# Spreading the next head's transposes over twelve turns, and dividing the sums from a raw copy

### Which function is being tuned?

```python
hn = rms_norm(x, g_mix) * (1.0 + sc1) + sh1
mq, mk, mv, fq, fk, fv, f_logit = jnp.split(hn @ w_in, offs, axis=-1)
# 8 MoBA heads: q, k normed and rotated; each query keeps its top-3 past blocks of 256 keys and its own block
# 8 FoX heads: q, k normed; bias of cumulative log forget gates
s = einsum('bhqd,bhsd->bhqs', q, k) * dh ** -0.5      # + bias or block mask, causal
p = softmax(s)
o = einsum('bhqs,bhsd->bhqd', p, v)                   # dh = 64, T = 2048, 16 heads in all
x = x + gt1 * (o @ w_out)
# then norm, up-projection, causal conv of width 3, SwiGLU, down-projection, residual
```

### What does the change do?

The 32 tiles of the next head (16 of queries, 16 of keys) are transposed two or three to a turn in twelve turns of the head. They still form four groups of eight in bank 7; a group's first tile waits until the group before it has been copied out, and its last tile releases the copy. The groups end in turns 2, 7, 11 and 15. A closed sum (128 x 4 x 65, float32) is copied raw from bank 6 into one of two new buffers; this copy releases the bank, and reciprocal and multiply read the copy. A new semaphore `on_sb` counts the multiplies, and the waits of the output transposes and of the buffers go by it; the third load of up-projection weights, which reuses the buffers' space, waits for the last multiply.

```diff
+    o_raw = [sb(t2_o + 8192 + 1040 * q_, 260, F32).rearrange("p (q d) -> p q d", q=4) for q_ in range(2)]
...
-    TJ = {}
-    for hg in range(15):
-        for grp in range(4):
-            TJ[SLOTS * hg + (3, 5, 8, 13)[grp]] = (hg + 1, grp)
+    T_TURNS = [(0, 0, 3), (1, 3, 6), (2, 6, 8), (4, 8, 11), (6, 11, 14), (7, 14, 16),
+               (9, 16, 19), (10, 19, 22), (11, 22, 24), (13, 24, 26), (14, 26, 29), (15, 29, 32)]
+    TJ = {SLOTS * hg + q_: (hg + 1, t0, t1) for hg in range(15) for (q_, t0, t1) in T_TURNS}
...
-    t_before = {n: sum(1 for n_ in TJ if n_ < n) + 4 for n in TJ}
...
-        def qk_transposes(hg, grp):
+        def qk_transposes(hg, t0, t1):
...
-            for s_ in range(8):
-                last = e.transpose(out=pbank_bf(7)[0:W, s_ * 128:(s_ + 1) * 128],
-                                   in_=src[:, (grp % 2) * 8 + s_, h, 0:W], identity=ident_b)
-            last.then_inc(qk_ps, 1)
+            for t_ in range(t0, t1):
+                last = e.transpose(out=pbank_bf(7)[0:W, (t_ % 8) * 128:(t_ % 8 + 1) * 128],
+                                   in_=(QS, KS)[t_ // 16][:, t_ % 16, h, 0:W], identity=ident_b)
+            return last
...
             if n in TJ:
-                e.wait_ge(qk_sb, t_before[n])
-                qk_transposes(*TJ[n])
+                hg, t0, t1 = TJ[n]
...
+                if t0 % 8 == 0:
+                    e.wait_ge(qk_sb, 4 * hg + t0 // 8)
+                last = qk_transposes(hg, t0, t1)
+                if t1 % 8 == 0:
+                    last.then_inc(qk_ps, 1)
...
                 if k >= 2:
-                    e.wait_ge(o_sb, k - 1)
-                e.reciprocal(out=rden[k % 2], in_=ob[:, :, 64]).then_inc(den_sb, 1)
+                    e.wait_ge(on_sb, k - 1)
+
+                raw = o_raw[k % 2]
+                e.tensor_copy(out=raw, in_=ob).then_inc(o_sb, 1)
+                e.wait_ge(o_sb, k + 1)
+                e.reciprocal(out=rden[k % 2], in_=raw[:, :, 64]).then_inc(den_sb, 1)
                 e.wait_ge(den_sb, k + 1)
...
-                tt(oN[p_ % 2][:, 4 * c:4 * c + 4, (hg % 2) * 64:(hg % 2) * 64 + 64], ob[:, :, 0:64],
-                   rden[k % 2].unsqueeze(2).to_broadcast([128, 4, 64]), ALU.mult).then_inc(o_sb, 1)
-            if n in TJ:
-                qk_evict(*TJ[n])
+                tt(oN[p_ % 2][:, 4 * c:4 * c + 4, (hg % 2) * 64:(hg % 2) * 64 + 64], raw[:, :, 0:64],
+                   rden[k % 2].unsqueeze(2).to_broadcast([128, 4, 64]), ALU.mult).then_inc(on_sb, 1)
+            if n in TJ and TJ[n][2] % 8 == 0:
+                qk_evict(TJ[n][0], TJ[n][2] // 8 - 1)
```

More of the change, by code:

```diff
@@ L374, in build_program @@
     s_ps, p_sb, pv_ps = S("s_ps"), S("p_sb"), S("pv_ps")
-    den_sb, o_sb = S("den_sb"), S("o_sb")
+    o_sb, den_sb, on_sb = S("o_sb"), S("den_sb"), S("on_sb")
     oT_in = [[S(f"oT_in{q_}{c}") for c in range(4)] for q_ in range(2)]
@@ L413, in sync_program @@
             for c in range(4):
-                e.wait_ge(o_sb, 4 * (2 * pr + 1) + c + 1)
+                e.wait_ge(on_sb, 4 * (2 * pr + 1) + c + 1)
                 e.dma_start_transpose(out=oT[:, pr, c * 512:(c + 1) * 512].rearrange("p (i t) -> p i t", i=4),
@@ L571, in pool_program @@
         for m in range(3):
+            if m == 2:
+                e.wait_ge(on_sb, 64)
             e.dma_start(out=wupb[m], in_=wup_v[:, m]).then_inc(wup_in[m], 16)
@@ L690, in pe_program @@
                     e.wait_ge(qk_sb, grp)
-                qk_transposes(0, grp)
+                qk_transposes(0, 8 * grp, 8 * grp + 8).then_inc(qk_ps, 1)
             elif it[0] == "G1":
@@ L741, in pe_program @@
             if n in TJ:
-                e.wait_ge(qk_sb, t_before[n])
-                qk_transposes(*TJ[n])
+                hg, t0, t1 = TJ[n]
+                if hg == 8 and t0 == 0:
+                    e.wait_ge(gain_sb, 32)
+                    e.wait_ge(pads, 14)
+                    e.wait_ge(cum_sb, 27)
+                if t0 % 8 == 0:
[3 more added lines that the diff above has]
+                    last.then_inc(qk_ps, 1)
             m = n - LOOK
```

### What does the profiler show before the change?

One profiled execution on the slowest core, in us unless ns is written; L12 is line 12 of the kernel. 1 busy time (PEld: TensorE's weight loads), 2 busy tenths in 40 slices (PEclk: granted clock), 3 DMA queues, 4 the chain that ended last, 5 costly groups with the idle time before them and its releaser, 6 DMA issues.

```text
span 1087.6 us, 21755 instructions; the slowest of 8 cores (1077.9 to 1087.6 us)
## 1 busy us (share of the span) xinstructions
PE 1001.7 (92%) x7574; PEld 543.2 (50%) x7648; DVE 633.9 (58%) x969; ACT 566.3 (52%) x762; POOL 242.9 (22%) x288
## 2 busy tenths in 40 slices
PE   0489999989899999989999989999999999999998
PEld 0445555434567666766655534444444444444443
DVE  1457434577453233232245669995797649875985
ACT  3367334444799999998944534440354104521430
POOL 1123456523100000240000024440133203320330
PEclk9899999999899999998999989999999999999999
DMA  9956438312011010378500024321142203320316
GB/s 239 291 146 160 78 57 139 52 28 40 2 22 21 17 17 17 94 151 196 156 6 2 1 60 97 77 39 20 39 116 40 39 1 80 77 39 1 78 69 241
DMA packets 35081, 82.75 MB, mean 76 GB/s; under 512 B 19488, under 2 KB 19488, under 8 KB 32544
## 3 DMA queue, kind: packets, MB, share of 16 engines
q1 hardware_dynamic: 29648, 55.13, 17.5%
q0 software_dynamic: 5328, 26.23, 14.8%
HBM read 94.99 MB, written 8.39 MB: 95 GB/s over the span
## 4 chain that ended last, share of the span: by engine, by line
PE 76%; DVE 9%; issue 7%; DMA 4%; ACT 3%; SPq 0%; DVEq 0%; ACTq 0%
PE psum L589 65%; PE psum L758 7%; DVE arena L1217 5%; DMA arena<-w_ada 4%; DVE arena L959 2%; PE psum L612 2%; PE psum L633 1%; PE psum L802 1%; ACT arena L914 1%; ACT arena L855 1%; ACT arena L882 1%; DVE arena L1164 0%; DVE arena L1208 0%; DVE arena L1036 0%; PE psum L700 0%
## 5 line engine op out<-in xcount | busy, mean ns | idle before, releaser
L589 PE MATMUL psum<-arena 128*128 128x512 bf16 (+11 forms) x4566 | 892.6, 343 | 64.0 <-DVE arena L1008 41.7
L589 PEld LDWEIGHTS psum<-arena 128*128 128x128 bf16 (+3 forms) x4640 | 390.5, 99 | 460.7 <-issue 86.5
L914 ACT ACTIVATE arena<-psum 128x1024 bf16<-128x1024 f32 x272 | 252.5, 1075 | 11.4 <-PE psum L589 9.6
L1217 DVE SCALAR_TENSOR_TENSOR arena<-psum,arena 128x1023 f32<-128x1023 f32 (+1 forms) x176 | 224.6, 1280 | 32.7 <-ACT arena L951 22.6
L959 DVE TENSOR_TENSOR arena<-psum,arena 128x1024 f32<-128x1024 f32 (+7 forms) x254 | 174.2, 701 | 111.4 <-PE psum L589 94.6
L583 POOL TENSOR_TENSOR arena<-arena 128x1024 bf16<-128x1024 f32 x44 | 108.0, 2454 | 449.1 <-ACT arena L917 238.8
L951 ACT ACTIVATE arena<-psum,arena 128x1024 f32<-128x1024 f32 x88 | 105.8, 1202 | 84.8 <-PE psum L589 69.9
L758 PEld LDWEIGHTS psum<-arena 128*128 128x128 bf16 x2176 | 98.1, 98 | 53.5 <-issue 18.9
L758 PE MATMUL psum<-arena 128*128 128x65 bf16 x2176 | 112.2, 195 | 10.4 <-DVE arena L959 6.8
L950 ACT ACTIVATE arena<-psum 128x2 f32<-128x2 f32 x44 | 7.5, 171 | 185.0 <-PE psum L589 179.6
L1164 DVE RECIPROCAL arena<-psum 128x4 f32<-128x4 f32 x64 | 11.7, 183 | 149.3 <-PE psum L758 149.2
(11 more groups left out here) (89 smaller groups left out, 389.9 us busy)
## 6 DMA issues: line engine op xcount, KB each, us to landing
arena<-x SPq DMA_DIRECT2D x32, 512.0 KB, 15.7
arena<-w_up POOLq DMA_DIRECT2D x22, 512.0 KB, 5.2
arena<-w_down SPq DMA_DIRECT2D x22, 512.0 KB, 3.7
arena<-w_ada SPq DMA_DIRECT2D x4, 2048.0 KB, 31.3
arena<-w_ada POOLq DMA_DIRECT2D x8, 1024.0 KB, 10.9
out<-arena SPq DMA_DIRECT2D x15, 512.0 KB, 2.7
arena<-w_in POOLq DMA_DIRECT2D x6, 1024.0 KB, 11.3
arena<-w_out SPq DMA_DIRECT2D x8, 512.0 KB, 4.3
```

The costliest lines, as they stand in the source:

```text
L589: return e.matmul(out, lhsT=lhsT, rhs=rhs, start=start, stop=stop)
L914: e.activation(out=pt[n % NPT], in_=psum[:, ((n + 2) % 3) * 1024:((n + 2) % 3) * 1024 + 1024], func=AF.Exp).then_inc(p_sb, 1)
L1217: return e.scalar_tensor_tensor(out=cbuf[:, c_lo:c_hi], in0=src, scalar=cw[:, q_, ch:ch + 1], in1=cbuf[:, c_lo:c_hi], op0=ALU.mult, op1=AL ...
```

### How long did it take before?

| what | value |
|---|---|
| runs, median | 1087.88 us |
| profiled execution, its time | 1089.18 us |
| profiled execution, span of the slowest core (core 2) | 1087.6 us |
| spans of the eight cores | 1077.9 to 1087.6 us |
| PE busy | 1001.7 us (92%) |
| VectorE busy | 633.9 us (58%) |
| ScalarE busy | 566.3 us (52%) |
| exponentials, L914, 272 of them | idle before them 11.4 us, of which 9.6 us wait for PE L589 |
| transposes, L612, PE busy, 512 of them | 39.9 us |
| copies of transposed groups, L1154, 60 of them | 41.2 us, 686 ns each |
| reciprocals, L1164, 64 of them | 11.7 us, 183 ns each |

### What happened to the run time?

Change in run time: +1.8%.

With the change the kernel takes 1107.99 us (median of five runs) against 1088.98 us before (median of five); the ratio is 1.0177, 95% interval 1.0155 to 1.0198, about 19 us slower. The profiled execution took 1107.99 us, with a span of 1106.5 us on its slowest core (1099.0 to 1106.5 us over the cores).

The account below looks back on a forecast made before the run. ScalarE's exponentials set the pace before; with the change, TensorE's turns, transposes, bank waits and stalls sum to about 16.6 us per head against 15.93, 0.7 us over 15 heads, about 10 us slower: 1097 us, range 1086 to 1106.

Parts of the forecast that it names:

- the exponentials set the pace: Attention stage: ScalarE's exponentials bound it, 17 per head in 15.69 us, one every 0.92 us; TensorE has slack.
- at most some 4 us could be gained: Attention stage: exponentials lose about 0.25 us per head to a late score, at most some 4 us recoverable over 16 heads.
- the raw copy of a closed sum takes 0.42 us: VectorE, closed sum: the copy is estimated at 0.42 us, like the multiply of the same width.
- frees the bank 0.35 us sooner: Sum bank: released after one copy instead of reciprocal, gap and multiply (0.18 + 0.17 + 0.42 us), 0.35 us sooner.
- 0.75 forecast: Turns 3, 5 and 8: copy and hand-overs, some 0.75 us, stand against a score of 0.25 to 0.45 us.
- the evictions would stand behind the sum's chain: VectorE, turns 2 and 7: evictions wait behind copy, reciprocal and multiply, ending 2.4 us after the turn's last sum.
- TensorE would need 16.6 us per head: Attention, TensorE: about 16.6 us per head where 15.93 stood, 0.7 us over 15 heads, about 10 us slower.
- The turns: TensorE, per head: seventeen turns of scores and sums at 0.67 us each.
- The bank waits: TensorE, turns 3, 5 and 8: waits for the sum bank no longer filled by transposes, 1.0 us per head.
- The stalls: TensorE, turns 4 and 9: waits for late evictions, about 1.0 and 0.8 us per head, 1.8 us in the sum.
- The transposes: TensorE, per head: 32 transposes at 0.07 us each.
- swallow the stalls: Attention: the scores' lead over the exponentials absorbs the stalls, the 0.25 us per head vanish, 1084 us; chance of faster 0.14.

### Why the kernel became slower, and where the prediction was off

**The main cause.** VectorE copies each group of eight transposed tiles out of its PSUM bank (the eviction) before TensorE may transpose the next group. The change spreads the transposes so that two groups of a head end in turns in which a sum also closes, and there VectorE, in program order, runs raw copy, reciprocal and multiply before it copies the group out. TensorE comes to the next group two turns later and waits for it: 13.4 us of idle matmul time in the attention, where the kernel before had none. With that eviction moved right behind the raw copy and all else as changed, the kernel took 1.0028 times the time of before (1.0008 to 1.0047); with the next groups begun one turn later it took 1.0030 (1.0006 to 1.0053). Two different edits that remove this wait each give back some 16 of the 19 us (1.0177 down to 1.003).

**What is behind the rest.** With the raw copy alone, the transposes eight to a turn as before, the kernel took 0.9948 (0.9925 to 0.9971). So half of the change is a gain of 5.7 us, and spreading costs 0.8% even without the eviction's wait. Eight transposes in a turn used to cover the time in which VectorE reads the bank of the sums out, and two or three elsewhere do not: TensorE's waits for that bank are 0.2 us with the raw copy alone and 15.6 us in the kernel with the eviction moved forward. With the spreading alone, divided in the bank, they were 35.1 us and the kernel took 1109.77 and 1115.13 us, without any wait for an eviction. The waits do not add: between the end of a sum in turn 2 and the first transposes of turn 4 lie 2.23 us on VectorE, and a bank wait in turn 3 falls inside them. I read this from the changed kernel's trace; no run took away the bank waits and kept the eviction's.

**Point by point.** A head has 17 turns, numbered from 0.

- That the exponentials set the pace, and that at most some 4 us could be gained: right within the noise. With the raw copy alone the kernel gained 5.7 us (3 to 8), and over all cores of those executions the median span fell from 1080.3 to 1076.2 us. The exponentials' idle time fell from 11.4 to 5.6 us on the cores profiled, but some 5 of the 11.4 us are a stretch that the other cores before did not have.
- That the raw copy of a closed sum takes 0.42 us and frees the bank 0.35 us sooner: right, 0.428 us, and the next sum opened 0.76 us after the last one closed (0.75 forecast). The Trainium skill's page "VectorE: DVE Perf Modes", section "Why PSUM operands drop a tier", says that an fp32 operand in PSUM holds an instruction to the lowest rate; the trace agrees: copies from PSUM took 215 ns for 64 columns and 280 ns for 128 before, about 1 ns a column.
- That the evictions would stand behind the sum's chain and stall TensorE in turns 4 and 9: right in mechanism. The chain took 2.23 us instead of 2.4, above all because VectorE began the eviction 0.34 us into a multiply of 0.43 us.
- That TensorE would need 16.6 us per head, where 15.93 stood before, so that the kernel loses 10 us: this is the step that failed. The sum was 17 turns at 0.67 us, 32 transposes at 0.07 us, 1.0 us of bank waits (for the bank of the sums) and 1.8 us of stalls (for the evictions). These make 16.4 us, not 16.6, and so 0.5 us a head and some 7 us. TensorE needed 17.24 us (496.65 to 513.89 in the trace, turn 0 to turn 0).
  - The turns were too cheap, and this is the largest error: about 12.5 us, 0.74 each, against 11.4. The 0.67 came from turns of undivided scores, while in seven of the 17 the scores are three to eight shorter matmuls (turn 16 lasted 1.04 us without transposes). The 12.5 is an estimate: what is left of the 17.24 when the next three terms are taken off.
  - The bank waits were too small: four turns (3, 5, 8 and 13), not three, are met by them. These lasted 1.18 + 1.31 + 1.27 + 1.21 = 4.97 us. With the raw copy alone the same four turns also lasted 4.97 us in a head (425.68 to 436.03 in its trace), with all 32 transposes in them. Less these, by an estimate, 3.1 to 3.3 us would do, so some 1.7 to 1.9 us are lost, against 1.0. The idle time that the profile puts down to these waits is 15.1 us, 1.0 us per head; the turns grew by more than that.
  - The stalls were too large: turn 4 lasted 1.46 us, where 0.62 before and 0.20 of transposes make 0.82, and turn 9 lasted 1.54 against 1.10 with the eviction early, 1.1 us together against 1.8.
  - The transposes were too dear: turn 6 with three of them lasted 0.85 us where 0.68 is undisturbed, 0.06 us each, and 1.8 us a head against 2.24.
  - By these lengths 15 heads lose 15 x (17.24 - 15.93) = 20 us, and the attention lost 18.6.
- The error behind the sum: it was a small difference between two large numbers. 16.6 for 17.24 is 4% short, and half of the result. That the forecast is no farther off is in part luck: the stalls and transposes set too high, and the slip in the addition, stood against the turns and bank waits set too low.
- What the sum left out: ScalarE also loses the overlap of its instructions at each gap, 6.2 us of busy time over the stage. The Trainium skill, "ScalarE: Activation LUTs", section "What ACT_TABLE_LOAD costs", says that consecutive ACTIVATEs overlap by about 93 ns; the trace agrees, 1.02 us alone and 0.92 us in a stretch. This sets no pace of its own here: TensorE did, and the gaps are what it left.
- That the scores, computed ahead of the exponentials, might by this lead swallow the stalls, for 1084 us: they did not. The lead can swallow only what TensorE makes up within the head, and at 17.24 us of TensorE a head against 15.69 us of exponentials there was nothing to make it up with.

### What carries over to other kernels?

When a producer's work is spread or moved, look on the consumer's engine at what else falls into the same turn: in program order a short copy that another engine needs soon waits behind a chain that nobody needs soon. Put first what another engine waits for, then what only memory waits for; here one such swap is worth 16 us. And work that seems to delay an engine may be covering a wait of the same engine; before it is moved away, ask what will stand in its place, and forecast the new total turn by turn, not by one mean.

### What did the runs show of the hardware that was not expected?

- Dividing from the copy in SBUF is no faster than dividing from the bank: the multiply of 128x256 mostly took 0.42 to 0.43 us from either (0.424 us from the bank before). Beside a TENSOR_TENSOR of POOL (GpSimd), 2.35 us long, it is slower. Before, a multiply that read the bank took 0.42 us within such an instruction. After, three multiplies that read the copy took 0.73, 1.83 and 2.23 us, and each ended 0.28 to 0.29 us behind the one of POOL. With the raw copy alone five took 1.28 to 2.47 us in the same way, and that kernel was still the fastest. What the copy buys is only the earlier release, and it costs this exposure.
- On VectorE an eviction that waits for nothing in front of it began up to 0.1 us before the multiply ahead of it ended (501.00 against 500.66 + 0.43), so durations of neighbouring instructions must not simply be added.
- What an exponential adds to ScalarE's busy time depends on its neighbours, 1.02 us behind a gap and 0.92 us a piece in a stretch, so the busy time of an engine that starves rises too: 252.5 to 258.7 us with the same 272 instructions. The page's mean goes the other way, 1075 ns before and 1039 ns after, because in a stretch the records overlap: with the raw copy alone it is 1225 ns, and 272 of these would make 333 us where the busy time is 250.6 us.
